# Starting the recurrent block's input product by halves of its contraction in a hybrid decoder kernel

## The chip, the cores and the metric

The kernel runs on one core of one Trainium2 chip. The metric is the device time of one execution in microseconds, as a median over runs. TensorE, VectorE, ScalarE, GpSimd and SyncE are written PE, DVE, ACT, POOL and SP, as in the profile; PEld is PE's weight load.

## The reference, cut to what matters

Two layers of width 1024 work on 256 positions in float32. Only the start of the first layer matters here:

```
mod = silu(c) @ ada_w[0] + ada_b[0]          # 6 * 1024 columns: sh1, sc1, g1, sh2, sc2, g2
h = rms_norm(x, g) * (1 + sc1) + sh1
xb, yb = split(h @ w_in)                     # 1024 -> 2 * 1024
xc = causal conv of width 4 over xb
r, i = sigmoid(xc @ ga + ga_b), sigmoid(xc @ gx + gx_b)   # 8 blocks of 128
a = exp(-8 * r * softplus(-lam));  b = sqrt(1 - a*a) * (i * xc)
hs = scan(a, b);  y = (hs * gelu(yb)) @ w_out
```

After it follow a dense SwiGLU, shared K/V and windowed attention, and an expert layer that takes the greater part of the time.

## The kernel before, in words

All engines have their programs written out by hand, and each works its instructions off strictly in order, waiting on counting semaphores. Most helpers on ACT and DVE (`then`) also wait for each instruction's own end before the next.

**Weights.** SP issues all weights as "units" of 2 MB in the order of the calls to `unit(...)`, through a ring of seven slots. Unit number u waits until unit u - 7 has been used (`last_use`), and behind a waiting unit everything on SP's queue waits. The first seven are the modulation units `ada` 0 to 3 (512 columns of `ada_w` each: shift, shift, scale, scale), `in` 0, `ada` 4 and `in` 1. Behind these SP issues six small loads, then the gate weights, `ada` 5 and 6, `in` 2, `ada` 7 and 8, `in` 3.

**Modulation.** For v below 4 PE multiplies the whole unit (`ada_as_row`), ACT copies the row sums out (`row_out`), PE folds them into four columns (`ada`), and DVE adds the bias into `mod` (`ada` on DVE). From v = 4 on DVE does the product in eight steps (`ada_chunks`). `affine` makes the factor (1 + scale) * g. ACT then writes H, chunk by chunk of 128 of the contraction (line 748). `keep_clock` issues matmuls whose result nobody reads.

**Input product.** `mix_in(T)` makes two of the eight column blocks of xb from all eight chunks of H (16 products of two matmul records each); T = 0, 1 read `in` 0 and T = 2, 3 `in` 1. `side_in(T)` makes yb in the same way from `in` 2 and `in` 3.

**Recurrence.** ACT's `first_tap(T)` takes two blocks out of PSUM, DVE's `conv(k)` adds the other three taps, PE's `gates(k)` makes both gate products of a block, for which two PSUM banks serve in turn: from k = 2 on it waits for `gate_free` of block k - 2, which ACT's `gate_acts(k)` signals with the second of its three activations. `decay(k)` on ACT takes the exponential and a square; it needs another activation table than the gates, and `table(...)` loads one. Before, ACT runs three decays, `first_tap(3)`, the fourth decay, then the table load and `gate_acts(4)`.

Of the kernel before, what the change touches and what calls it, by code (L numbers as in the profile page):

```python
# [27 lines left out]
ALU = mybir.AluOpType  # L28
ACT = mybir.ActivationFunctionType
# [20 lines left out]
UC = 512  # L50
# [22 lines left out]
def build(nc, x, c, positions, inv_freq, ada_w, ada_b, mix_norm, ffn_norm, a_w_in, a_conv_w, a_conv_b,  # L73
# [3 lines left out]
    with ctx:  # L77
# [256 lines left out]
        def cols_of(w, c0):  # L334
            src = w.rearrange("(k p) n -> p k n", p=P)[:, :, c0:c0 + UC]
            return [(lambda s: s[:, 0:KC * UC].rearrange("p (k n) -> p k n", k=KC), src)]
# [17 lines left out]
        def unit(name, parts, used_by):  # L354

            name_of[name] = len(units)
            units.append(parts)
            last_use.append(used_by)
# [16 lines left out]
        def ada_used(v):  # L375

            return (row_mm, v + 1) if v < ADA_ROWS else (ada_sum, ada_sum_at(v))
# [64 lines left out]

        ADA_LATE = [v for v in range(10, 10 + ADA_IN_DENSE) if ada_turn_at_step.get(v, DSTEPS) >= DSTEPS]

        def ada_unit(v):
            w, v0 = (ada_w[0], 0) if v < 12 else (kv_ada_w, 12) if v < 16 else (ada_w[1], 16)
            unit(("ada", v), cols_of(w, (v - v0) * UC), ada_used(v))

        def in_unit(i):
            unit(("in", i), cols_of(a_w_in[0], i * UC), (xb_full if i < 2 else yb_full, 2 * (i % 2) + 2))  # L450
# [1 line left out]
        def out_unit(i):  # L452
            unit(("out", i), cols_of(a_w_out[0], i * UC), (out_full, 2 * i + 2))

        for v in range(4):
            ada_unit(v)
        in_unit(0)
        ada_unit(4)
        in_unit(1)
        unit("gates", [  # L460
            (lambda s: s[:, 0:1024].rearrange("p (k n) -> p k n", k=8), a_ga_w[0].rearrange("b c d -> c b d")),
            (lambda s: s[:, 1024:2048].rearrange("p (k n) -> p k n", k=8), a_gx_w[0].rearrange("b c d -> c b d"))],
# [222 lines left out]
        def _(act):  # L685
            step = Signal(act_step)

            def then(ins, signal=None):

                s = signal or step  # L690
                s.up(ins)
                act.wait_ge(s.sem, s.n)
# [17 lines left out]
            def norm(q, affines, chunks=KC):  # L710
                table(ACT.Sqrt)
                for i in range(4):
                    act.wait_ge(x_new, 4 * q + i + 1)
                    then(nc.scalar.activation(B[:, 2 * i:2 * i + 2, :], xT[:, 2 * i:2 * i + 2, :], ACT.Square), sqs)
                act.wait_ge(stat_mm, q + 1)
                then(nc.scalar.activation(rms[:, :], stat_bank(q)[:, 0:SEQ], ACT.Sqrt, bias=eps[:, 0:1]), rmss)
                if q == 2:
                    for v in ADA_LATE:
                        ada_copy(v)
                if q == 3:  # L720
                    table(ACT.Exp)
                if affines:
                    act.wait_ge(mod_ready, q + 1)
                for dst, a0, sh0 in affines:
                    for k in range(chunks):
                        act.wait_ge(xn_done, 4 * q + k // 2 + 1)
                        then(nc.scalar.activation(dst[:, k, :], A[:, k, :], ACT.Identity, scale=aff[:, a0 + k:a0 + k + 1],
                                                  bias=mod[:, sh0 + k:sh0 + k + 1]), h_sig)
# [3 lines left out]
            def row_out(v):  # L732
                act.wait_ge(row_mm, v + 1)
                then(nc.scalar.activation(ada_acc(v), row_bank(v)[:, :], ACT.Copy), rd)

            norm(0, [])
            row_out(0)
            row_out(1)
            then(nc.scalar.activation(lru[:, 0, :], cols[:, CB_LAM:CB_LAM + 8], ACT.Abs), la)
            then(nc.scalar.activation(lru[:, 1, :], lru[:, 0, :], ACT.Exp, scale=-1.0), la)  # L740
            row_out(2)
            act.wait_ge(lam_d, 1)
            then(nc.scalar.activation(lru[:, 3, :], lru[:, 2, :], ACT.Ln), la)
            row_out(3)
            for k in range(KC):
                act.wait_ge(xn_done, k // 2 + 1)
                act.wait_ge(mod_ready, 1)
                then(nc.scalar.activation(H[:, k, :], A[:, k, :], ACT.Identity, scale=aff[:, k:k + 1],
                                          bias=mod[:, k:k + 1]), h_sig)

            table(ACT.Sigmoid)
            gf, ls, bt, yf = Signal(gate_free), Signal(lru_a), Signal(lru_beta), Signal(yb_free)
# [8 lines left out]
            def first_tap(T):  # L761
                act.wait_ge(xb_full, T + 1)
                for k in (2 * T, 2 * T + 1):
                    then(nc.scalar.activation(C[:, k, :], side_bank(T)[:, SEQ * (k % 2):SEQ * (k % 2) + SEQ],
                                              ACT.Identity, scale=cols[:, CB_CONVW + 24 + k:CB_CONVW + 25 + k],
                                              bias=cols[:, CB_CONVB + k:CB_CONVB + k + 1]), tp)
# [13 lines left out]
            first_tap(0)  # L780
            first_tap(1)
            act.wait_ge(lam_d, 2)
            for k in range(2):
                gate_acts(k)
            first_tap(2)
            for k in range(2, 4):
                gate_acts(k)
            for k in range(3):
                decay(k)
            first_tap(3)  # L790
            decay(3)
            table(ACT.Sigmoid)
            for k in range(4, KC):
                gate_acts(k)
# [245 lines left out]
        def _(dve):  # L1040
# [15 lines left out]
                                    bank[(0, 1, 6, 7)[i]][:, :].rearrange("p (a n) -> p a n", a=2)), xs)  # L1056
            ad, mr = Signal(ada_done), Signal(mod_ready)

            def affine(a0, sc0, g0, signal=None):
                then(v_.scalar_tensor_tensor(out=aff[:, a0:a0 + 8], in0=mod[:, sc0:sc0 + 8], scalar=1.0,  # L1060
                                             in1=cols[:, g0:g0 + 8], op0=ALU.add, op1=ALU.mult), signal)

            def gate(i, g0):
                then(v_.tensor_scalar(gate1[:, 8 * i:8 * i + 8], mod[:, g0:g0 + 8], 1.0, None, ALU.add))
# [20 lines left out]
            def ada(v):  # L1085

                dve.wait_ge(ada_mm, v + 1)
                total = ada_bank(v)[:, 0:4]
                if v in TURNED:
                    total = bank[2 + v % 2][:, P:2 * P].rearrange("p (j m) -> p j m", m=32)[:, :, 0]  # L1090
                then(v_.tensor_tensor(mod[:, 4 * v:4 * v + 4], total, cols[:, 4 * v:4 * v + 4], ALU.add), ad)
                if v == 3:
                    affine(0, 8, CA_MIX, mr)
                elif v == 5:
                    gate(0, 16)
                elif v == 9:
                    affine(8, 32, CB_FFN, mr)
                elif v == 11:
                    gate(1, 40)
                elif v == 15:  # L1100
                    affine(16, 56, CB_KVN)
                elif v == 19:
                    affine(24, 72, CA_MIX + 8, mr)
                elif v == 21:
                    gate(2, 80)
                elif v == 25:
                    affine(32, 96, CB_FFN + 8, mr)
                elif v == 27:
                    gate(3, 104)
# [10 lines left out]
            dve.wait_ge(cact_ready, 1)  # L1120
            ld = Signal(lam_d)
            norm(0)
            dve.wait_ge(lam_a, 2)
            then(v_.tensor_scalar(lru[:, 2, :], lru[:, 1, :], 1.0, None, ALU.add), ld)
            for v in range(ADA_ROWS):
                ada(v)

            then(v_.tensor_scalar(lru[:, 4, :], lru[:, 2, :], -1.0, None, ALU.add))
            then(v_.tensor_scalar(lru[:, 5, :], lru[:, 4, :], 0.0, None, ALU.is_equal))
# [6 lines left out]
            then(v_.tensor_scalar(lru[:, 6, :], cols[:, CB_LAM:CB_LAM + 8], -1.0, 0.0, ALU.mult, ALU.max))  # L1136
            then(v_.tensor_tensor(lru[:, 4, :], lru[:, 4, :], lru[:, 6, :], ALU.add))
            then(v_.tensor_scalar(s8, lru[:, 4, :], -LRU_C, None, ALU.mult), ld)
            ada_chunks(4)

            def angles():
                dve.wait_ge(misc_in, 96)
# [31 lines left out]

            for k in range(4):
                conv(k)
            ada(4)
            ada_chunks(5)
            for k in range(4, 6):
                conv(k)  # L1180
            ada_chunks(6)
            for k in range(6, KC):
                conv(k)
            ada(5)
            for k in range(4):
                gated(k)
# [335 lines left out]
        def _(pe):  # L1522
# [91 lines left out]
            ada_as_row(1)  # L1614
            keep_clock(bank[5][:, :], 4)
            ada(1)
            keep_clock(bank[5][:, :], 4)
            pe.wait_ge(row_done, 1)
            ada_as_row(2)
            keep_clock(bank[5][:, :], 4)  # L1620
            ada(2)
            keep_clock(bank[5][:, :], 12)
            pe.wait_ge(row_done, 2)
            ada_as_row(3)
            keep_clock(bank[5][:, :], 3)
            ada(3)
            keep_clock(bank[5][:, :], 4)

            def in_products(T, k, a, **how):

# [3 lines left out]

            def mix_in(T):

                if T:
                    for a in range(2):
                        for k in range(KC):
                            last = in_products(T, k, a, start=k == 0, stop=k == KC - 1)  # L1640
                else:
                    for k in range(KC):
                        pe.wait_ge(h_done, k + 1)
                        for a in range(2):
                            last = in_products(T, k, a, start=k == 0 and a == 0, stop=k == KC - 1, skip_group_check=True)
                last.then_inc(xb_full, 1)

            def side_in(T, halves=range(2)):

# [21 lines left out]
                return mm(out_half(a), w[:, k, i * P:(i + 1) * P], C[:, k, :], start=k == 0 and a % 2 == 0,  # L1671
                          stop=k == KC - 1, skip_group_check=True)

            mix_in(0)
            mix_in(1)
            for k in range(2):
                gates(k)
            ada(4)
            mix_in(2)
            for k in range(2, 4):  # L1680
                gates(k)
            mix_in(3)
            for k in range(4, 6):
                gates(k)
            ada(5)
            side_in(0, [0])
            for k in range(6, KC):
                gates(k)
            side_in(0, [1])
            side_in(1)  # L1690
            ada(6)
# [423 lines left out]
```

## Time and profile before

| | us |
|---|---|
| median of 3 runs | 1434.19 |
| lowest and highest run | 1433.49, 1435.07 |
| span of the profiled execution | 1433.3 |
| PE busy in it | 1397.1 (97%) |
| DVE busy | 417.0 (29%) |
| ACT busy | 292.6 (20%) |

The profiled execution's own device time is not recorded beside its span; the median of the runs lies 0.9 us above the span, which is taken for what lies around it. Times in the trace count from the start of the span. A timeline row reads: start, duration, engine, line, operation, output<-input, shapes, count, and in brackets the idle time before it with what ended it.

### The profile page before, as it was taken

Reading aid. Unit: us, or ns where it says so; the run is one execution under the profiler, and the core shown is the slowest. Engines: PE = TensorE matmul, PEld = TensorE weight load, DVE = VectorE, ACT = ScalarE, POOL = GpSimd, SP = SyncE. Lnnn points to the kernel's source line nnn. Section 1 sums busy time; section 2 is a strip of 40 time slices with the busy share of each in tenths; the row PEclk is TensorE's granted clock in tenths of the full one; section 3 lists DMA queues with packets and bytes.
Section 4 is the critical chain, followed back from the end, with each engine's and each line's share of the span. In section 5 each row is a group of like instructions: output and inputs, shape, how many; then the busy total and the mean of one; then the engine's idle time right before and its main releaser. Section 6 shows DMA issues by size and latency. Waiting matters only on the chain.

```text
span 1433.3 us, 33512 instructions
## 1 busy us (share of the span) xinstructions
PE 1397.1 (97%) x15569; PEld 1045.5 (73%) x15570; DVE 417.0 (29%) x759; ACT 292.6 (20%) x519; POOL 30.4 (2%) x50
## 2 busy tenths in 40 slices
PE   8999999999989999999999999999999999999997
PEld 4887999999537776667767766776776776776774
DVE  2795998987686310000000000000000000000000
ACT  3562444444435300110010010000000000001001
POOL 1000000000000020000000000000000000000000
PEclk9999999999998999999999999999999999999999
DMA  9999589999642369999999999999999999999991
GB/s 353 343 380 340 174 292 316 318 322 330 256 182 101 120 240 358 368 390 371 402 408 378 402 408 378 402 408 387 397 406 401 388 403 398 389 402 405 393 385 24
DMA packets 172830, 484.39 MB, mean 338 GB/s; under 512 B 6416, under 2 KB 33264, under 8 KB 172688
## 3 DMA queue, kind: packets, MB, share of 16 engines
q1 hardware_dynamic: 170288, 474.17, 87.2%
q0 software_dynamic: 1680, 5.90, 1.8%
q8 instruction: 124, 2.03, 0.6%
q10 hardware_dynamic: 720, 2.14, 0.4%
q14 instruction: 18, 0.15, 0.0%
HBM read 476.95 MB, written 5.24 MB: 336 GB/s over the span
## 4 chain that ended last, share of the span: by engine, by line
PE 92%; DVE 3%; SPq 3%; ACT 1%; issue 0%; DMA 0%; POOL 0%; ACTq 0%; DVEq 0%
PE psum L1961 36%; PE psum L1964 26%; PE psum L1717 5%; PE psum L1718 5%; PE psum L1719 5%; PE psum L1526 3%; PE psum L1633 3%; SPq L588 2%; PE psum L1829 2%; PE psum L1671 2%; PE psum L1763 1%; PE psum L1570 1%; DVE H L1082 1%; PE psum L1533 1%; PE psum L1782 0%; PE psum L1591 0%
## 5 line engine op out<-in xcount | busy, mean ns | idle before, releaser
L1964 PE MATMUL psum<-ring,xe 128*32 128x256 f32 x2688 | 591.4, 379 | 0.0
L1961 PE MATMUL psum<-ring,xe 128*32 128x512 f32 (+1 forms) x5376 | 590.0, 486 | 0.7 <-ACT xe L938 0.7
L1964 PEld LDWEIGHTS psum<-ring,xe 128*32 128x32 f32 x2688 | 292.9, 110 | 96.3
L1961 PEld LDWEIGHTS psum<-ring,xe 128*32 128x32 f32 x5376 | 219.9, 110 | 83.5 <-issue 5.2
L1964 PE MATMUL psum<-ring,hT 128*32 128x256 f32 x1152 | 256.1, 381 | 0.0
L1961 PE MATMUL psum<-ring,hT 128*32 128x512 f32 (+1 forms) x2304 | 255.6, 488 | 0.0
L1439 DVE TENSOR_TENSOR hs<-sg,psum 128x768 f32<-128x768 f32 x24 | 22.9, 954 | 646.3 <-PE psum L1964 646.3
L1964 PEld LDWEIGHTS psum<-ring,hT 128*32 128x32 f32 x1152 | 126.4, 110 | 41.1 <-issue 0.8
L1717 PE MATMUL psum<-fh,dhi 128*128 128x256 f32 x384 | 109.9, 286 | 3.7 <-DVE fl L1245 2.5
L1961 PEld LDWEIGHTS psum<-ring,hT 128*32 128x32 f32 x2304 | 94.0, 110 | 25.4 <-issue 1.1
L975 ACT ACTIVATE hT<-psum 128x768 f32<-128x768 f32 x24 | 19.4, 810 | 446.9 <-PE psum L1526 446.9
L1718 PE MATMUL psum<-fl,dhi 128*128 128x256 f32 x384 | 108.7, 283 | 0.0
L1719 PE MATMUL psum<-fh,dlo 128*128 128x256 f32 x384 | 108.6, 283 | 0.0
L817 ACT ACTIVATE dhi<-ring 128x1024 fp32r<-128x1024 f32 x72 | 75.9, 1060 | 90.8 <-PE psum L1719 86.5
L1211 DVE TENSOR_TENSOR dlo<-ring,dhi 128x1024 fp32r<-128x1024 f32 x72 | 88.2, 1225 | 7.3 <-ACT dhi L817 5.1
L1717 PEld LDWEIGHTS psum<-fh,dhi 128*128 128x128 f32 x384 | 73.6, 192 | 5.0 <-issue 3.5
L1718 PEld LDWEIGHTS psum<-fl,dhi 128*128 128x128 f32 x384 | 73.7, 192 | 0.0
L1719 PEld LDWEIGHTS psum<-fh,dlo 128*128 128x128 f32 x384 | 73.7, 192 | 0.0
L1082 DVE SCALAR_TENSOR_TENSOR sqb<-ring,cact,sqb 128x512 f32<-128x512 f32 x84 | 63.0, 750 | 2.2
L1633 PE MATMUL psum<-H,ring 128*128 128x256 f32 x256 | 56.6, 380 | 0.7 <-DMA ring<-in_a_w_in 0.7
L1717 PE MATMUL psum<-gh,dhi 128*128 128x256 f32 x192 | 55.4, 289 | 0.0
L1719 PE MATMUL psum<-gh,dlo 128*128 128x256 f32 x192 | 54.3, 283 | 0.0
(281 smaller groups left out, 1293.3 us busy)
## 6 DMA issues: line engine op xcount, KB each, us to landing
ring<-in_m_w_gu SPq DMA_DIRECT2D x96, 2048.0 KB, 14.7
ring<-in_m_w_down SPq DMA_DIRECT2D x56, 2048.0 KB, 14.6
ring<-in_ada_w SPq DMA_DIRECT2D x24, 2048.0 KB, 15.8
ring<-in_m_w_gu SPq DMA_DIRECT2D x32, 1024.0 KB, 12.0
ring<-in_f_w_gu SPq DMA_DIRECT2D x24, 1024.0 KB, 14.2
ring<-in_f_w_down SPq DMA_DIRECT2D x6, 2048.0 KB, 14.7
ring<-in_a_w_in SPq DMA_DIRECT2D x4, 2048.0 KB, 19.5
ring<-in_kv_ada_w SPq DMA_DIRECT2D x4, 2048.0 KB, 8.6
```

The source lines that it names most:

```text
L588: sp.dma_start(dst(ring[s]), src).then_inc(ring_full[s], 16)
L817: nc.scalar.activation(dhi[:, n % WB, :], dense_raw(t, part), ACT.Copy).then_inc(dhi_ready, 1)
L1082: then(v_.scalar_tensor_tensor(out=ada_acc(v), in0=w, scalar=cact[:, k:k + 1], in1=ada_acc(v), op0=ALU.mult, op1=ALU.add), asum if k == KC ...
L1211: v_.tensor_tensor(dlo[:, n % WB, :], dense_raw(*dense_steps[n]), dhi[:, n % WB, :].bitcast(F32), ALU.subtract).then_inc(dlo_ready, 1)
L1526: return nc.tensor.transpose(dst, src, i)
L1633: return mm(side_bank(T % 4)[:, SEQ * a:SEQ * a + SEQ], w[:, k, i * P:(i + 1) * P], H[:, k, :], **how)
L1671: return mm(out_half(a), w[:, k, i * P:(i + 1) * P], C[:, k, :], start=k == 0 and a % 2 == 0, stop=k == KC - 1, skip_group_check=True)
L1717: mm(o, hi, xs[0], start=start, stop=False, skip_group_check=True)
L1718: mm(o, hi, xs[1], start=False, stop=False, skip_group_check=True)
L1719: return mm(o, lo, xs[0], start=False, stop=stop, skip_group_check=True)
L1961: mm(banks[TB * j:TB * j + TB, c0:c0 + n], block(j, j), w[:, c0:c0 + n], start=first, stop=last, skip_group_check=True)
L1964: ins = mm(banks[TB * TBLKS:, 256 * r:256 * r + 256], block(TBLKS, r), w[:, 768:1024], start=first and r % 2 == 0, stop=last, skip_group_c ...
```

## The change

The second and third units change their content (`ada_at`: unit 1 now loads the first half of the scale, unit 2 the second half of the shift), so that after two units the factor and shift of the first four chunks are known. `in` 0 moves from the fifth to the third place, `in` 1 from the seventh to the sixth, `ada` 4 from the sixth to the seventh. ACT writes H in two halves, PE does the products of chunks 0 to 3 for T = 0 and T = 1 between the modulation rows, and the rest after them. `mix_in(2)` now stands ahead of `gates(0)` and `mix_in(3)` ahead of `gates(2)`; `ada(4)` and `ada(5)` move back. ACT runs `first_tap(2)` and `first_tap(3)` earlier and all four decays together. DVE does four convolutions ahead of `ada_chunks(4)`.

```diff
+        ada_at = lambda v: {1: 2, 2: 1}.get(v, v)
...
-        for v in range(4):
+        for v in range(2):
             ada_unit(v)
         in_unit(0)
+        for v in range(2, 4):
+            ada_unit(v)
+        in_unit(1)
         ada_unit(4)
-        in_unit(1)
         unit("gates", [
...
+            def first_h(half):
+                act.wait_ge(mod_ready, half + 1)
+                for k in range(4 * half, 4 * half + 4):
+                    act.wait_ge(xn_done, k // 2 + 1)
+                    then(nc.scalar.activation(H[:, k, :], A[:, k, :], ACT.Identity, scale=aff[:, k:k + 1],
+                                              bias=mod[:, k:k + 1]), h_sig)
+
             norm(0, [])
             row_out(0)
             row_out(1)
+            first_h(0)
...
             row_out(3)
-            for k in range(KC):
...
+            first_h(1)
...
             act.wait_ge(lam_d, 2)
+            first_tap(2)
             for k in range(2):
                 gate_acts(k)
-            first_tap(2)
+            first_tap(3)
             for k in range(2, 4):
                 gate_acts(k)
-            for k in range(3):
+            for k in range(4):
                 decay(k)
-            first_tap(3)
-            decay(3)
             table(ACT.Sigmoid)
...
+                c = 4 * ada_at(v)
+                then(v_.tensor_tensor(mod[:, c:c + 4], total, cols[:, c:c + 4], ALU.add), ad)
+                if v == 1:
+                    affine(0, 8, CA_MIX, mr, 4)
+                elif v == 3:
+                    affine(4, 12, CA_MIX + 4, mr, 4)
...
             for k in range(4):
                 conv(k)
+            ada_chunks(4)
+            for k in range(4, 6):
+                conv(k)
             ada(4)
             ada_chunks(5)
-            for k in range(4, 6):
+            for k in range(6, KC):
                 conv(k)
             ada_chunks(6)
-            for k in range(6, KC):
-                conv(k)
             ada(5)
...
             ada(1)
-            keep_clock(bank[5][:, :], 4)
-            pe.wait_ge(row_done, 1)
-            ada_as_row(2)
-            keep_clock(bank[5][:, :], 4)
-            ada(2)
             keep_clock(bank[5][:, :], 12)
-            pe.wait_ge(row_done, 2)
-            ada_as_row(3)
-            keep_clock(bank[5][:, :], 3)
-            ada(3)
-            keep_clock(bank[5][:, :], 4)
...
+            def mix_in_part(T, half):
+
+                for k in range(4 * half, 4 * half + 4):
+                    pe.wait_ge(h_done, k + 1)
                     for a in range(2):
...
-            mix_in(0)
-            mix_in(1)
+            mix_in_part(0, 0)
+            pe.wait_ge(row_done, 1)
+            ada_as_row(2)
+            mix_in_part(1, 0)
+            ada(2)
+            pe.wait_ge(row_done, 2)
+            ada_as_row(3)
+            keep_clock(bank[5][:, :], 3)
+            ada(3)
+            keep_clock(bank[5][:, :], 6)
+            mix_in_part(0, 1)
+            mix_in_part(1, 1)
+            mix_in(2)
             for k in range(2):
                 gates(k)
-            ada(4)
-            mix_in(2)
+            mix_in(3)
             for k in range(2, 4):
                 gates(k)
-            mix_in(3)
+            ada(4)
             for k in range(4, 6):
                 gates(k)
-            ada(5)
             side_in(0, [0])
             for k in range(6, KC):
                 gates(k)
+            ada(5)
             side_in(0, [1])
```

## Rows read from the trace of the kernel before

**Rows 1.** Page, part 4: the chain that ended last, by engine.

```profile
PE 92%; DVE 3%; SPq 3%; ACT 1%; issue 0%; DMA 0%; POOL 0%; ACTq 0%; DVEq 0%
```

**Rows 2.** That chain in order of time: start us, us, what.

```profile
4.63 5.26 SPq L588
9.93 5.25 SPq L588
...
46.45 5.50 DMA ring<-in_a_gx_w
...
72.94 3.56 PE psum L1633 x16
...
78.23 10.36 PE psum L1633 x48
88.59 0.79 PE psum L1591 x8
```

**Rows 3.** Transfers that SP issued at 4.63, 9.93 and 50.08: size, us to landing.

```profile
ring<-in_ada_w SPq DMA_DIRECT2D x1, 2048.0 KB, 19.5
...
ring<-in_ada_w SPq DMA_DIRECT2D x1, 2048.0 KB, 20.7
...
ring<-in_a_w_in SPq DMA_DIRECT2D x1, 2048.0 KB, 19.0
```

**Rows 4.** Timeline of SP's queue: the issue of `in` 2.

```profile
50.08 3.51 SPq L588 DMA_DIRECT2D ring<-in_a_w_in  x1
```

**Rows 5.** Timeline, 23 to 51 us: modulation rows, H and the first products.

```profile
23.45 1.02 PE L1533 MATMUL psum<-ones,ident 128*128 128x512 bf16 x4
...
28.08 2.75 PE L1533 MATMUL psum<-ones,ident 128*128 128x512 bf16 x12
...
30.80 1.92 PE L1579 MATMUL psum<-ring,dup 128*32 128x512 f32 x16
...
33.58 1.02 PE L1591 MATMUL psum<-ones,qw 128*128 128x1 f32 x8
...
35.19 5.03 ACT L748 ACTIVATE H<-A,mod,aff 128x256 f32<-128x256 f32 x8 [1.75 <-DVE aff L1060]
...
36.21 14.05 PE L1633 MATMUL psum<-H,ring 128*128 128x256 f32 x64 [0.72 <-DMA ring<-in_a_w_in]
```

**Rows 6.** Timeline of DVE: one modulation unit's steps, one pair of convolutions.

```profile
42.15 5.48 DVE L1082 SCALAR_TENSOR_TENSOR sqb<-ring,cact,sqb 128x512 f32<-128x512 f32 x7
...
47.67 3.07 DVE L1163 SCALAR_TENSOR_TENSOR C<-psum,cols,C 128x255 f32<-128x255 f32 x6
```

**Rows 7.** Timeline of ACT, 61 to 77 us: tap, table loads, decays, gates.

```profile
61.90 1.16 ACT L764 ACTIVATE C<-psum,cols 128x256 f32<-128x256 f32 x2 [5.57 <-PE psum L1633]
...
66.18 1.28 ACT L777 ACT_TABLE_LOAD   x1
...
67.48 0.51 ACT L777 ACTIVATE A<-A,lru 128x256 f32<-128x256 f32 x1
...
68.47 0.51 ACT L777 ACTIVATE A<-A,lru 128x256 f32<-128x256 f32 x1
...
72.70 1.28 ACT L702 ACT_TABLE_LOAD   x1
...
74.73 0.47 ACT L772 ACTIVATE G<-psum,cols 128x256 f32<-128x256 f32 x1
...
76.29 0.47 ACT L772 ACTIVATE G<-psum,cols 128x256 f32<-128x256 f32 x1
```

**Rows 8.** Timeline of PE: two long pauses in the attention stage.

```profile
409.65 0.66 PE L1526 MATMUL psum<-ident,qw 128*128 128x128 f32 x4 [2.67 <-DVE qw L1320]
...
431.52 0.66 PE L1526 MATMUL psum<-ident,qw 128*128 128x128 f32 x4 [3.09 <-DVE qw L1320]
```

**Rows 9.** Busy time in two stretches; after POOL's the granted clock, DMA share, GB/s.

```profile
52.00:128.00 76.00, 76.00 (x375) 67.58 (x376) 57.51 (x104) 39.43 (x70) 0.00 (x0) 1.00 1.02 367
430.00:450.00 20.00, 16.54 (x90) 12.68 (x92) 13.46 (x52) 11.75 (x40) 0.00 (x0) 0.74 0.45 179
```

More of the change, by code:

```diff
@@ L443, in build @@
         ADA_LATE = [v for v in range(10, 10 + ADA_IN_DENSE) if ada_turn_at_step.get(v, DSTEPS) >= DSTEPS]
+        ada_at = lambda v: {1: 2, 2: 1}.get(v, v)
         def ada_unit(v):
             w, v0 = (ada_w[0], 0) if v < 12 else (kv_ada_w, 12) if v < 16 else (ada_w[1], 16)
-            unit(("ada", v), cols_of(w, (v - v0) * UC), ada_used(v))
+            unit(("ada", v), cols_of(w, (ada_at(v) - v0) * UC), ada_used(v))
         def in_unit(i):
@@ L722, in norm @@
                 if affines:
-                    act.wait_ge(mod_ready, q + 1)
+                    act.wait_ge(mod_ready, q + 2)
                 for dst, a0, sh0 in affines:
@@ L744, in _ @@
             row_out(3)
-            for k in range(KC):
[L746 to L749, printed above, removed]
+            first_h(1)
             table(ACT.Sigmoid)
@@ L1057, in _, with affine @@
             ad, mr = Signal(ada_done), Signal(mod_ready)
-            def affine(a0, sc0, g0, signal=None):
-                then(v_.scalar_tensor_tensor(out=aff[:, a0:a0 + 8], in0=mod[:, sc0:sc0 + 8], scalar=1.0,
-                                             in1=cols[:, g0:g0 + 8], op0=ALU.add, op1=ALU.mult), signal)
+            def affine(a0, sc0, g0, signal=None, n=8):
+                then(v_.scalar_tensor_tensor(out=aff[:, a0:a0 + n], in0=mod[:, sc0:sc0 + n], scalar=1.0,
+                                             in1=cols[:, g0:g0 + n], op0=ALU.add, op1=ALU.mult), signal)
             def gate(i, g0):
@@ L1090, in ada @@
                     total = bank[2 + v % 2][:, P:2 * P].rearrange("p (j m) -> p j m", m=32)[:, :, 0]
-                then(v_.tensor_tensor(mod[:, 4 * v:4 * v + 4], total, cols[:, 4 * v:4 * v + 4], ALU.add), ad)
-                if v == 3:
-                    affine(0, 8, CA_MIX, mr)
+                c = 4 * ada_at(v)
[4 more added lines that the diff above has]
+                    affine(4, 12, CA_MIX + 4, mr, 4)
                 elif v == 5:
@@ L1122, in _ @@
             norm(0)
+            ada(0)
+            ada(1)
             dve.wait_ge(lam_a, 2)
             then(v_.tensor_scalar(lru[:, 2, :], lru[:, 1, :], 1.0, None, ALU.add), ld)
-            for v in range(ADA_ROWS):
-                ada(v)
+            ada(2)
+            ada(3)
             then(v_.tensor_scalar(lru[:, 4, :], lru[:, 2, :], -1.0, None, ALU.add))
@@ L1138, in _ @@
             then(v_.tensor_scalar(s8, lru[:, 4, :], -LRU_C, None, ALU.mult), ld)
-            ada_chunks(4)
             def angles():
@@ L1635, in mix_in @@
             def mix_in(T):
-                if T:
-                    for a in range(2):
[L1639 to L1646, printed above, removed]
+                for a in range(2):
+                    for k in range(KC):
+                        last = in_products(T, k, a, start=k == 0, stop=k == KC - 1)
+                last.then_inc(xb_full, 1)
+            def mix_in_part(T, half):
+                for k in range(4 * half, 4 * half + 4):
+                    pe.wait_ge(h_done, k + 1)
+                    for a in range(2):
+                        last = in_products(T, k, a, start=k == 0 and a == 0, stop=k == KC - 1, skip_group_check=True)
+                if half:
+                    last.then_inc(xb_full, 1)
             def side_in(T, halves=range(2)):
@@ L1672, in mix_out @@
                           stop=k == KC - 1, skip_group_check=True)
-            mix_in(0)
-            mix_in(1)
+            mix_in_part(0, 0)
+            pe.wait_ge(row_done, 1)
+            ada_as_row(2)
+            mix_in_part(1, 0)
+            ada(2)
+            pe.wait_ge(row_done, 2)
+            ada_as_row(3)
+            keep_clock(bank[5][:, :], 3)
+            ada(3)
+            keep_clock(bank[5][:, :], 6)
+            mix_in_part(0, 1)
+            mix_in_part(1, 1)
+            mix_in(2)
             for k in range(2):
                 gates(k)
-            ada(4)
-            mix_in(2)
+            mix_in(3)
             for k in range(2, 4):
                 gates(k)
-            mix_in(3)
+            ada(4)
             for k in range(4, 6):
                 gates(k)
-            ada(5)
             side_in(0, [0])
```

## The prediction, made before the changed kernel ran

> **What bounds the kernel now.** I read the page's chain first. PE carries 92% of it [rows 1], so what delays PE at the start is still there at the end, unless a later wait for something else swallows it. I then read the chain in order of time. Until 52.0 us it runs through SP's queue and the landing of the gate weights (46.45 + 5.50); from there PE is busy without a pause to 128 us (76.0 of 76.0 us) [rows 2, 9]. Thus the stage has two parts: up to 52 us PE lives from hand to mouth on arriving units, and behind 52 us every microsecond of PE's order counts. Next I took the landing of single transfers. The third unit lands at 4.63 + 19.5 = 24.1 us, the fourth at 9.93 + 20.7 = 30.6, and the fifth (`in` 0) ends PE's wait at 36.2 [rows 2, 3, 5]: one unit takes 5.6 to 6.5 us. `in` 2, which PE uses from 72.94 us, is issued at 50.08 and lands at 69.1 [rows 2 to 4]. So PE now has 3.8 us to spare on it, and no order of PE's work alone can bring that half of `side_in(0)` forward by more.
>
> The marker for the sum is the start of `side_in(0,[1])`, at 78.23 us in the profile [rows 2]. At this point the kernels before and after have done the same work but for `ada` results that nobody is waiting for, and what follows has the same order in both.
>
> **The change, part by part: PE up to the last xb product.** Nothing moves before the second `ada`, behind which keep-clock matmuls begin at 23.45. Twelve of them now take 2.75 us [rows 5], to 26.2. `in` 0, now third, has landed at 24.1. ACT begins H 1.61 us after an `ada` begins (35.19 - 33.58) and takes 0.63 a chunk (5.03 / 8) [rows 5]; the second `ada` begins 0.9 before the keep-clock, so the four chunks are written from 24.2 to 26.7, while PE needs one each 0.87. The eight products of `mix_in_part(0,0)` are 16 records at 0.217 (10.36 / 48) [rows 2], 3.5 us, to 29.7. PE then waits for the fourth unit and takes up the row at 30.7; a row costs 1.9 [rows 5], to 32.6. `mix_in_part(1,0)` ends at 36.1 and `ada(2)` at 36.9, at 0.79 each [rows 2]. The fifth unit is there by 36.2, so its row runs without a wait. Its `ada` begins 2.78 after the row does (33.58 - 30.80), at 39.7, and the second half of H has its first chunk at 39.7 + 1.61 + 0.63 = 41.9 [rows 5]. Six keep-clock matmuls fill this time. From 42.0 us PE runs the second halves (7.0), `mix_in(2)` (7.0), two gates (four products at 0.43, 1.73) and `mix_in(3)` (7.0), to 64.7 us. The gate weights, at 52.0, are no longer waited for.
>
> The early halves therefore do bring something: PE stands at 49.0 with work for which it had to wait until 50.3, and fills the pause before 52.0.
>
> **ACT from 64.7 us.** This is where I expect the loss. Before, ACT did three decays while PE made `mix_in(3)`, and `gate_acts(4)` came out early enough. Now both `mix_in` calls come first, so `first_tap(3)` and `gate_acts(2)`, `gate_acts(3)` start only when PE reaches the end of `mix_in(3)`; four decays and two table loads stand behind them, ahead of `gate_acts(4)`. The sum: start 0.1 after PE, 64.8. A tap and two `gate_acts` took 66.18 - 61.90 = 4.28, to 69.1. The table load up to the first exponential took 1.30 and each decay 0.99, four of them 3.96 [rows 7], to 74.35. From the load of the gate table to the end of the second activation of `gate_acts(4)` it is 74.73 + 0.47 - 72.70 = 2.50, to 76.85. The next gate comes free 76.29 - 74.73 = 1.56 later, at 78.4 [rows 7].
>
> **PE from 64.7 us.** Gates 2 and 3 go to 66.4, `ada(4)` to 67.2, gate 4 to 68.1. Gate 5 waits for the second activation of `gate_acts(3)`, at 69.1 - 0.54 = 68.55, and ends at 69.4. `in` 2 has landed at 69.1, so half of `side_in(0)` runs to 72.9. Gate 6 waits for ACT until 76.9: PE idles 4.0 us. Gate 7 waits until 78.4 and ends at 79.3. `ada(5)`, moved behind it, ends at 80.1. Against 78.23 that is 1.9 us late, if PE works at the same speed.
>
> **DVE and SP at nothing.** DVE's result of `ada(4)` comes at 67.4, `ada_chunks(5)` costs 0.5 + 5.48, and the last pair of convolutions 3.07 [rows 6]: block 6 is ready at 75.1, block 7 at 76.6. ACT's 76.9 and 78.4 cover both; without that cover gate 6 would still wait to 75.1. The lru steps and the first convolutions lie beside PE's products. On SP, `ada` 6 reuses the slot of `in` 0, so its issue waits for PE's 49.0, and `in` 2, `ada` 7 and the rest wait behind it. In the profile `in` 2 was issued at 50.08, after the issue of `ada` 6 had ended, so 49.0 moves nothing; if it cost 1 us, `in` 2 would land at 70.1 and eat 0.7 of the idle 4.0. The extra H `affine` of DVE and the content of units 1 and 2 are of the same size as before and cost nothing on the path.
>
> Behind the marker I see no other wait that grows. The scan on DVE begins later by about one `ada_chunks` (6.0), since `ada_chunks(5)` and `(6)` now follow the later gates, but between the marker and the first output product PE has 112 records of `side_in`, 24 us at 0.217 [rows 2].
>
> **The clock during the 4.0 us.** The granted clock is 1.00, its full level of 2.4 GHz, from 52 to 128 us [rows 9]. In the attention stage, PE paused 2.67 us and the clock held; it paused 3.09 us up to 431.52, with only small matmuls and transposes about it, and from 430 to 450 us the mean granted clock is 0.74. As the lower level is half, 1.2 GHz, that is 20 * 0.26 / 0.5 = 10.4 us at it [rows 8, 9]. The new pause of 4.0 us is longer than the one after which it fell, so I take it that it falls as the pause ends, at about 76.9. The trace has no pause of this kind between dense products, so I bound the price from both sides. If the clock rises as soon as products are dense again, only gates 6 and 7 (1.73 each in place of 0.86) and `ada(5)` (1.2 in place of 0.79) are slow: the marker is at 81.6, 3.4 late. If it stays low as long as in the row, to 87.3, half of the 5.7 us from 81.6 is lost as well, 2.85: 6.2 late. I take the middle, 4.8; the sum is 1434.2 + 4.8 = 1439.0 us, since the profiled span of 1433.3 has 0.9 around it to the median.
>
> The Trainium skill, page "TensorE: Matmul & The Clock Gate", section "Why this matters for your kernels", tells writers to keep PE's idle gaps between bursts of matmuls short, because a long one sends the clock back to half. By that rule the sum is the 1439.0; by the row of the shorter pause alone it would be 1436.1. That rule, the trace agrees with at 3.09 us.
>
> **The rivals.**
> *The clock holds.* For it: 2.67 us of idling did nothing [rows 8], and the pause lies between dense stretches of PE. Against it: it is half as long again. The time is 1434.2 + 1.9 = 1436.1, between 1435.2 and 1437.0 for errors of 1 us in the ACT and PE sums.
> *ACT does not hold gate 6.* If ACT's chain ends by 72.6 (it would have to be 4.3 us shorter than its rows), the landing of `in` 2 ends last: 69.1 + 3.5 + 1.73 + 0.79 = 75.1 against 78.23, a gain of 3.1, 1431.1. This is the faster side, and its limit. Each row of ACT speaks against it.
> *The early half does not start early.* If `in` 0 in third place came only with the fourth unit, the first eight products would follow the row at 32.6 and all behind it move by 3.5: 1439.6 with the clock held. The landing at 24.1 of a unit of the same size speaks against it [rows 3].
>
> **How the numbers follow.** Chances: the clock falls 0.50, it holds 0.32, ACT does not hold PE 0.08, no early start 0.05, something else 0.05. 0.2% or 2.9 us is about what a measurement of this kernel tells from no change. Slower by more: 0.50 + 0.05 + 0.02 of the rest, 0.57. Within: 0.32, 0.02 of the third case, 0.03 of the rest, 0.37. Faster: 0.06. Prediction 1439.0. The range goes from 1434.6, below the held clock with its error, to 1440.9, above the long low stretch (1440.4); it leaves out the gain and half of the rest. The likeliest case alone spans 1437.6 to 1440.4.
>
> **What would show it.** Products at 26 us, a row at 30.7, no wait for the gate weights; the last xb product near 64.7; gate 6 released by ACT near 76.9 after about 4 us of idling; `side_in(0,[1])` at 80 (clock full) to 82 with clock 0.5 about it. Gate 6 earlier than 75 would make the ACT part wrong; a clock of 1.00 in 76 to 86 us the clock part; a later `in` 2 than 70 the SP part.

## The result and the profile after

The changed kernel takes 1438.05 us (median of 18 runs, 1436.16 to 1441.13) against 1434.34 for the kernel before on the same chips (18 runs): a ratio of 1.003, interval 1.0023 to 1.0038, 3.7 us slower. The forecast was 1439.0, slower. The profiled execution has a span of 1437.6 us, 4.3 more than the one before. Its own device time is 1439.39, so what lies around a span is 1.8 us (1.7 to 2.1 in all these runs) and not the 0.9 taken above; this execution was 1.3 us slower than its kernel's median, and the one of before, with 1.8 around its span, 0.8 slower. For the difference the medians' 3.7 us is the better figure.

The chain of work that ended last, in the changed kernel (start us, us, what), answers to [rows 2] and [rows 7]:

```profile
30.71 1.92 PE psum L1591 x16
32.63 3.65 PE psum L1635 x16
...
42.13 13.97 PE psum L1635 x64
...
57.82 6.92 PE psum L1635 x32
64.83 0.57 ACT C L772
...
69.12 1.28 ACT L785
...
73.92 0.42 ACT B L786
...
76.39 0.48 ACT G L780
77.01 1.19 PE psum L1668 x2
...
82.26 12.33 PE psum L1635 x48
94.59 0.79 PE psum L1603 x8
95.38 13.92 PE psum L1635 x64
```

From 30.7 to 64.7 us the chain is PE's (L1635 is the input product). Then it leaves PE: a tap, two `gate_acts`, a table load, four decays, another table load and the first two of the three activations of `gate_acts(4)` stand between the end of `mix_in(3)` and gate 6 at 77.01. This is the queue on ACT which the prediction added up, and here it is in the chain itself. From gate 6 on the chain is PE again, and the marker, `side_in(0,[1])`, stands at 82.26 in place of 78.23 [rows 2]. `side_in(2)` starts at 95.38; in the trace of before that line reads:

```profile
89.38 13.92 PE psum L1633 x64
```

The loss of 6.0 us is complete here. How PE saw it, in its timeline of the changed kernel:

```profile
69.64 3.62 PE L1635 MATMUL psum<-H,ring 128*128 128x256 f32 x16
77.01 1.19 PE L1668 MATMUL psum<-C,ring 128*128 128x256 f32 x2 [3.75 <-ACT G L780]
```

The pause is 3.75 us long. Behind it two matmul records of a gate take 1.19 us, where before the pause the same form took 0.67: the clock. Busy time in stretches of 2 us (columns as in [rows 9], the granted clock behind POOL):

```profile
72.00:74.00 2.00, 1.26 (x6) 0.76 (x4) 1.92 (x3) 1.87 (x5) 0.00 (x0) 1.00 1.05 386
74.00:76.00 2.00, 0.00 (x0) 0.00 (x0) 1.86 (x5) 1.94 (x4) 0.00 (x0) 0.92 1.06 389
76.00:78.00 2.00, 0.99 (x3) 0.84 (x4) 1.86 (x5) 1.87 (x5) 0.00 (x0) 0.50 1.05 388
...
84.00:86.00 2.00, 2.00 (x6) 1.63 (x5) 1.83 (x6) 1.87 (x5) 0.00 (x0) 0.52 1.05 385
86.00:88.00 2.00, 2.00 (x11) 1.76 (x10) 1.90 (x4) 1.89 (x5) 0.00 (x0) 1.00 1.05 386
```

Worked out from the 0.92 and the 0.52, the clock was at its lower level, 1.2 GHz, from about 75.7 to 85.9, some 10.2 us. It fell while PE was still idle, and PE was busy without a break from 77.01 on; dense `side_in` products filled the last 3.6 us.

Of the 6.0 us, 4.3 are left in the span, though neither kernel does anything different in the later stages. On the way the difference first grows. The first two lines are of the trace before, the others of the changed kernel:

```profile
143.77 0.36 PE L1717 MATMUL psum<-fh,dhi 128*128 128x256 f32 x1 [2.47 <-DVE fl L1245]
146.00:150.00 4.00, 4.00 (x36) 4.00 (x35) 3.80 (x11) 2.33 (x5) 0.00 (x0) 1.00 0.87 273
```

```profile
149.77 0.36 PE L1732 MATMUL psum<-fh,dhi 128*128 128x256 f32 x1 [2.48 <-DVE fl L1257]
150.00:154.00 4.00, 4.00 (x23) 4.00 (x23) 3.93 (x11) 1.48 (x4) 0.00 (x0) 0.59 1.10 348
417.12 1.12 PE L1538 MATMUL psum<-ident,qw 128*128 128x128 f32 x4 [2.67 <-DVE qw L1332]
416.00:421.00 5.00, 3.88 (x9) 2.17 (x10) 4.72 (x9) 0.60 (x1) 0.00 (x0) 0.66 0.00 0
```

Behind the same pause of 2.5 us the clock held before and fell in the changed kernel. The products at 417.12 are those at 409.65 in [rows 8], now 7.5 us later, so 1.5 us have come on top. Here the clock fell again, behind the pause of 2.67 us over which it held before. Further on in the attention stage, where the clock falls in the trace of before too [rows 8, 9], the 1.5 us are given back: the same products start at 444.52 before and at 450.66 in the changed kernel, 6.1 later. The 1.7 us that are then lost from the difference belong to the expert stage. PE's list products there (32 matmuls of two columns) ran in both executions, and the clock fell behind them in the one of before alone. Before, then the changed kernel, the stretches just behind these products:

```profile
562.00:566.00 4.00, 4.00 (x34) 1.91 (x37) 0.33 (x2) 0.00 (x0) 0.00 (x0) 0.57 1.03 411
```

```profile
568.00:572.00 4.00, 4.00 (x58) 2.50 (x61) 0.32 (x2) 0.00 (x0) 0.00 (x0) 1.00 1.03 412
```

At half speed for 0.86 of 4 us (4 x 0.43 / 0.5 = 3.4 us), PE lost 1.7 us there. Such falls in later stages come in some traces and not in others, so a single span can hide or add a microsecond or two. In what follows the start of `side_in(2)` (89.4 before, 95.4 after) is the sharper measure, and the ratio tells what is left of it.

### The profile page after: what moved, and what is told of

It is laid out like the page before. It is cut to its first block, busy times and chain, and to the rows that moved or that the text cites. A ratio compares the mean times of both kernels' runs of the same rounds, so it can differ in the third digit from the quotient of the medians.

```text
span 1437.6 us, 33509 instructions
## 1 busy us (share of the span) xinstructions
PE 1399.5 (97%) x15563; PEld 1049.0 (73%) x15564; DVE 417.1 (29%) x760; ACT 292.7 (20%) x519; POOL 30.5 (2%) x50
## 4 chain that ended last, share of the span: by engine, by line
PE 92%; DVE 3%; DMA 1%; ACT 1%; SPq 1%; issue 0%; POOL 0%; ACTq 0%; DVEq 0%
PE psum L1976 36%; PE psum L1979 25%; PE psum L1732 5%; PE psum L1733 5%; PE psum L1734 5%; PE psum L1635 4%; PE psum L1538 3%; PE psum L1844 2%; PE psum L1676 2%; DMA ring<-in_ada_w 1%; PE psum L1778 1%; PE psum L1582 1%; DVE H L1089 1%; PE psum L1545 1%; PE psum L1603 1%
## 5 line engine op out<-in xcount | busy, mean ns | idle before, releaser
L1635 PE MATMUL psum<-H,ring 128*128 128x256 f32 x256 | 58.6, 389 | 0.0
L1635 PEld LDWEIGHTS psum<-H,ring 128*128 128x128 f32 x256 | 49.7, 196 | 8.2 <-issue 0.8
```

What stands on the lines that cost most here:

```text
L1635: return mm(side_bank(T % 4)[:, SEQ * a:SEQ * a + SEQ], w[:, k, i * P:(i + 1) * P], H[:, k, :], **how)
```

## The experiments

Each ran beside the kernel before on the same chip, in five rounds. Expectations are quoted as they were recorded.

**The changed kernel again.** No edit, for a second trace.

> The changed kernel once more, for a second trace of it. Theory: the pause of 3.8 us at 73 to 77 us stands in each execution, and the clock falls in it in most of them: gate 6 near 77.0, clock 0.5 behind it, side_in(2) 4 to 6 us later than before (89.4); ratio 1.003. If the clock falls in some executions alone, side_in(2) may stand at 91.3 to 91.7 with the clock at 1.00, as where the pause was filled.

Ratio 1.003 (1.0019 to 1.004). Its chain has the same two lines within 0.1 us:

```profile
77.08 1.19 PE psum L1668 x2
...
95.39 13.92 PE psum L1635 x64
```

Both traces of the changed kernel show the pause and the fall, so neither is an accident of the first. The later falls are in both as well (0.59 in 150 to 154 us, 0.66 in 416 to 421).

**The pause filled.** Undoes the clock's fall and leaves ACT's queue as it is.

```diff
             side_in(0, [0])
+            pe.wait_ge(ada_done, 4)
+            keep_clock(bank[3][:, :], 15)
             for k in range(6, KC):
                 gates(k)
```

> The changed kernel, with 15 keep-clock matmuls into an unused PSUM bank (3.4 us) on PE ahead of gate 6. Theory: the pause of PE costs 1.9 us as idle time and the rest of the loss is the clock that falls in it. Then the granted clock is 1.00 from 74 to 90 us, side_in(0,[1]) starts near 80.1 (82.3 in the changed kernel's trace, 78.2 before), side_in(2) near 91.2 in place of 95.4, and the time is some 1.9 us above the kernel before, 1436.2, ratio 1.0013. Rival, the clock plays no part and what is lost comes from waiting alone: markers and time stay as in the changed kernel, ratio 1.003.

Ratio 1.0021 (1.0012 to 1.003). The chain, and the clock of the stretch:

```profile
80.40 10.47 PE psum L1635 x48
...
91.65 13.92 PE psum L1635 x64
```

```profile
74.00:78.00 4.00, 3.47 (x16) 1.56 (x13) 3.73 (x8) 3.81 (x8) 0.00 (x0) 1.00 1.05 386
...
145.00:150.00 5.00, 3.95 (x23) 3.98 (x24) 4.90 (x13) 1.82 (x6) 0.00 (x0) 0.72 1.09 354
```

Matmuls that nobody reads, in a pause that stays as long, move `side_in(2)` from 95.4 to 91.65. So 3.7 us of the 6.0 were the clock and 2.3 the waiting. The rival without a clock falls. The ratio came out above the 1.0013 that I expected, and its interval overlaps the changed kernel's, so it is the marker that shows the cause. In this trace, too, the clock fell behind the pause of 2.47 us, at about 147 us. That doesn't explain the ratio, for the whole span of this trace, 1434.8, is only 1.5 us above the one of before; what does is open.

**Gates ahead of the decays.** Takes away ACT's queue in front of gate 6.

```diff
-            for k in range(2, 4):
+            for k in range(2, KC):
                 gate_acts(k)
-            for k in range(4):
-                decay(k)
-            table(ACT.Sigmoid)
-            for k in range(4, KC):
-                gate_acts(k)
-            for k in range(4, KC):
+            for k in range(KC):
                 decay(k)
```

> The changed kernel, with ACT alone put in another order: gate_acts 2 to 7, then all eight decays, with one table change less each way. Theory: gate 6 waits for the four decays and two table loads. Then its release moves from 76.9 to about 75.1, where DVE's convolution of block 6 ends last, the pause shrinks from 3.8 to some 2 us, the clock stays at 1.00, side_in(0,[1]) starts near 78.4 and the time is that of the kernel before within 0.1%, 1434.5. Rival, the pause comes from in 2 landing late or from DVE: gate 6 is not released earlier, ratio 1.003. Rival, ACT's later decays now delay the scan: mix_out would start later than its products allow, above 103.5.

Ratio 1.0013 (1.0004 to 1.0022). The chain, PE's timeline and the clock:

```profile
94.64 13.92 PE psum L1630 x64
```

```profile
75.24 0.67 PE L1663 MATMUL psum<-C,ring 128*128 128x256 f32 x2 [1.93 <-issue]
...
76.79 1.19 PE L1663 MATMUL psum<-C,ring 128*128 128x256 f32 x2 [0.40 <-issue]
```

```profile
76.00:78.00 2.00, 1.60 (x5) 1.05 (x4) 1.89 (x4) 1.44 (x3) 0.00 (x0) 0.54 1.05 387
...
86.00:88.00 2.00, 2.00 (x10) 1.73 (x9) 1.90 (x4) 1.87 (x5) 0.00 (x0) 0.90 1.05 387
```

Gate 6 came at 75.24, as the theory said, so ACT's queue was what held it. But the clock, which I expected to hold, fell all the same in this trace. By the 0.54 it was low from about 76.2 on, after 1.93 us of idling and before the pause of 0.40 us, which begins at 76.4. `side_in(2)` started at 94.64. Half of the expectation is a miss: my reading that a pause has to reach some 3 us is wrong. The execution that was traced is the slowest of the eleven of this run (1440.68 us, median 1436.28), so the fall need not be in all of them.

**That short pause filled.** Eight keep-clock matmuls into the same unused bank ahead of gate 6, in the kernel of the last run.

> The run with gate_acts ahead of the decays (its pause of 1.9 us lies from 73.3 to 75.2, and the clock was at half from 76 to 86), with eight keep-clock matmuls (1.8 us) into an unused bank in that pause. Theory: even that short pause, with the short one behind gate 6, let the clock fall, and the fall is the whole loss of that run at side_in(2), 94.6. Then the clock stays at 1.00, side_in(0,[1]) starts at 78.4 to 78.6, side_in(2) near 89.7, ratio 1.000. Rival, gates ahead of the decays cost something of their own: side_in(2) above 91 with the clock at 1.00.

Ratio 1.0002 (0.999 to 1.0014), clock 1.00, and

```profile
90.07 13.92 PE psum L1630 x64
```

against 94.64: 4.6 us between these two traces, for a clock that fell behind 1.93 us of idling. The ratios of all runs differ by less, 0.0011 or 1.6 us, and their intervals overlap.

**Gates and convolutions first.** In addition, DVE's last convolutions stand ahead of its modulation work, and PE's `ada(5)` behind `side_in(0)`.

```diff
-            for k in range(4, 6):
+            for k in range(4, KC):
                 conv(k)
             ada(4)
             ada_chunks(5)
-            for k in range(6, KC):
-                conv(k)
             ada_chunks(6)
...
-            ada(5)
             side_in(0, [1])
+            ada(5)
```

> As the run with gate_acts ahead of the decays, and in addition DVE does the last two convolutions ahead of ada 4 and its chunks, and PE does ada(5) behind side_in(0). Theory: with ACT and DVE out of the way PE is bound by its own order and by the landing of in 2 at 69.1. Then no pause of PE above 0.6 us from 42 us on, second half of side_in(0) from about 74.8, side_in(2) near 86.8 in place of 89.4 before, and the time 2.6 us below the kernel before, 1431.7, ratio 0.998. Rival, in 2 or in 3 lands late because SP now waits longer for slots: a wait of PE for a transfer takes the place of the pause, ratio 1.000 or more.

Ratio 0.9985 (0.9976 to 0.9994): 1432.75 us, faster than both kernels. The chain:

```profile
74.95 3.45 PE psum L1628 x16
...
86.99 13.92 PE psum L1628 x64
```

`side_in(2)` starts 2.4 us earlier than before, once no other engine's order holds PE up. How much of this the halves bring, the last run tells. The longest pause of PE in 64 to 90 us is the 0.45 ahead of gate 5.

**Products in the pause.** The smallest mend of the changed kernel, on PE alone.

```diff
-            side_in(0, [0])
+            side_in(0)
             for k in range(6, KC):
                 gates(k)
             ada(5)
-            side_in(0, [1])
```

> The changed kernel with one move on PE: the second half of side_in(0), 3.45 us of products that need only in 2, stands ahead of gates 6 and 7 and so in the pause; ACT and DVE as in the changed kernel. Theory: the pause is a matter of order alone. Gate 6 still comes at 76.9 and gate 7 at 78.5, the longest pause is 0.6 us, the clock stays at 1.00 from 44 to 100 us, and side_in(2) starts at 91.65 - 3.45 = 88.2 (89.4 before, 95.4 in the changed kernel), ratio 0.999. Rival, ACT's chain shows again further down: gate_acts 6 and 7 and the later decays delay the scan, and mix_out starts later than its products allow (after 102.2), ratio 1.000 or more.

Ratio 0.9996 (0.9984 to 1.0008), 1433.67 us, clock 1.00 to 110 us. The chain:

```profile
88.26 13.92 PE psum L1635 x64
102.18 13.81 PE psum L1676 x64
```

ACT's queue is as long as before; it no longer matters, because 3.45 us of products lie beside it, and the output products follow without a wait. The rival of a later loss on the scan falls. What was 6.0 us late is now 1.1 early, though the time can't be told from the kernel before.

**The early halves alone.** PE and ACT from gate 0 on in the order of the kernel before, the rest as changed.

```diff
             mix_in_part(1, 1)
-            mix_in(2)
             for k in range(2):
                 gates(k)
-            mix_in(3)
+            mix_in(2)
             for k in range(2, 4):
                 gates(k)
             ada(4)
+            mix_in(3)
...
-            first_tap(2)
             for k in range(2):
                 gate_acts(k)
-            first_tap(3)
+            first_tap(2)
...
-            for k in range(4):
+            for k in range(3):
                 decay(k)
+            first_tap(3)
+            decay(3)
```

> One part of the change alone: units, H and the first products by halves as in the changed kernel, DVE as in it, but PE and ACT in the order of the kernel before from gate 0 on (mix_in(2) behind gates 0 and 1, mix_in(3) behind gates 2 and 3, three decays ahead of first_tap(3)). Theory: the halves alone bring nothing, since PE stands at 49.0 and then waits for the gate weights until 52.0, as before. Side_in(0,[1]) starts at 78.0 to 78.3, clock 1.00, ratio 1.000. Rival, the early halves bring their own gain: up to 1.3 us. Rival, the loss sits in the first part (units and modulation): ratio 1.003.

Ratio 1.0014 (1.0002 to 1.0026); I had expected 1.000. PE's wait for the gate weights, and its clock behind it:

```profile
52.21 1.22 PE L1669 MATMUL psum<-C,ring 128*128 128x256 f32 x2 [2.93 <-DMA ring<-in_a_gx_w]
```

```profile
52.00:54.00 2.00, 1.79 (x4) 1.51 (x5) 1.89 (x4) 0.00 (x0) 0.00 (x0) 0.53 1.03 393
54.00:56.00 2.00, 2.00 (x7) 1.60 (x6) 1.89 (x4) 1.50 (x4) 0.00 (x0) 0.62 1.06 393
```

PE was done earlier and waited longer for the same transfer, 2.93 us in place of 1.74. The clock fell for 3.4 us, and `side_in(0,[1])` started at 80.06.

**The same with that wait filled.** Twelve keep-clock matmuls ahead of gate 0.

> The early halves alone, with 12 keep-clock matmuls (2.7 us) into an unused bank ahead of gate 0, in the wait for the gate weights. Theory: without them the clock fell in this wait, and that is the whole loss of the run with the halves alone (side_in(0,[1]) at 80.1 against 78.2). Then it starts at 78.2 to 78.4, clock 1.00 from 44 to 90 us, ratio 1.000. Rival, the loss is in the order of work: marker at 79 or later with the clock at 1.00.

Ratio 1.000 (0.9991 to 1.001), and the chain stands where it stood before the change, to the hundredth:

```profile
78.23 10.36 PE psum L1636 x48
...
89.38 13.92 PE psum L1636 x64
```

So the halves alone gain nothing, because the gate weights land at 52.0 either way, and the loss of the run before this one was the clock.

**The late order alone.** Units and first products as before the change, PE, ACT and DVE in the changed order from gate 0 on.

```diff
+            mix_in(2)
             for k in range(2):
                 gates(k)
-            ada(4)
-            mix_in(2)
+            mix_in(3)
             for k in range(2, 4):
                 gates(k)
-            mix_in(3)
+            ada(4)
...
```

> The other part alone: units and first products as in the kernel before, but PE, ACT and DVE in the order of the changed kernel from gate 0 on. Theory: PE ends the products of T = 0 and 1 at 50.3 and mix_in(3) at 66.0, 1.3 later than in the changed kernel; ACT releases gate 6 at 78.1 after a pause of 4 us; side_in(0,[1]) at 81.4 if the clock holds and 83 to 85 if it falls. Ratio 1.002 to 1.005. Rival, the loss belongs to the units' new order: ratio 1.000.

Ratio 1.0056 (1.0041 to 1.007), from six runs. The chain:

```profile
36.64 20.99 PE psum L1632 x96
...
97.82 13.92 PE psum L1632 x64
```

`side_in(2)` started 8.4 us later than before: the loss lies in this part. That is 2.4 more than in the changed kernel, and not all of it is what the halves hide: the first product came 0.4 later in this trace than in [rows 5], and gate 6, after the same pause of 3.75 us, only 1.5 later than in the changed kernel (78.53). The size is above the range that I gave.

**The late order, mended, without the halves.** The last kernel with gates ahead of the decays and the convolutions first.

> The units and first products of the kernel before, with the late order in which gate_acts stand ahead of the decays and the last convolutions ahead of ada 4. Theory: of the 2.4 us by which side_in(2) came earlier where both were done with the early halves, 1.3 are those of the halves and 1.1 those of the order. Then side_in(2) starts near 88.3, no pause of PE above 0.6 us from 37 to 100 us, ratio 0.999. Rival, the halves bring nothing even there: side_in(2) at 87.0, ratio 0.9985. Rival, the order brings nothing: 89.4, ratio 1.000.

Ratio 0.9999 (0.9987 to 1.0011). The chain:

```profile
36.89 20.99 PE psum L1625 x96
...
88.80 13.92 PE psum L1625 x64
```

`side_in(2)` at 88.80 lies between two of the values that I had named (88.3 with the halves worth 1.3, 89.4 with the order worth nothing). But in this trace H, and with it the first product, came late: 36.89 in place of 36.21 [rows 5], and from there PE has no pause above 0.45 us. Without these 0.7 us `side_in(2)` would stand at 88.1. By this estimate the order is worth some 1.3 us and the halves some 1.1, the distance to the 86.99, near what I had expected. How far the start of H moves from run to run was not followed up.

## Why the prediction was right, point by point

**PE up to the last xb product.** Right: the first products at 25.82 (26.2), which rules out the rival of no early start, the row at 30.71 (30.7), second halves at 42.13 (42.0), `mix_in(3)` ending at 64.74 (64.7). From that row to the end of `mix_in(3)` PE did not wait, for the gate weights or anything else.

**ACT.** Right: gate 6 at 77.01 (76.9), with the table load at 69.12 (69.1) and the end of the decays at 74.34 (74.35) on the way. Two runs confirm that it is the queue and not a transfer: with another order on ACT gate 6 came at 75.24, and with products in the pause the queue cost nothing.

**SP and `in` 2.** Right: SP issued it at 50.05, to landing it took 18.9, 68.95 in all (69.1). The rival of a late `in` 2 is out.

**DVE.** Right: where ACT's cover was taken away, gate 6 waited for block 6 until 75.24 (75.1); DVE's last two convolutions ran from 73.62 to 76.69 there.

**Idle time of the pause.** 3.75 us (4.0). With the clock kept the marker stood at 80.40, 2.2 late (1.9).

**The clock.** It fell, as I took to be likelier. The size of this term was too low: 3.7 us at `side_in(2)` against the 2.9 in the sum, close to the upper bound of 4.3 that came from the long low stretch; it was low for 10.2 us (10.4). The lower bound did not come about, for the clock stayed low through 3.6 us of dense products. One term of it had no row behind it: `ada(5)` at the lower level, which I put at 1.2, took 1.50 (80.76 to 82.26). The reason that I gave for the fall was wrong. I argued that 4.0 us is longer than the 3.09 after which the clock fell, with 2.67 as the pause that it survived. But in one trace it fell behind 1.93 us of idling, it held over 2.47 and 2.67 us before and fell behind the same two pauses in both traces of the changed kernel, and it fell behind products of two columns on which PE is shown busy all the time. So the direction was right here without the rule that I took it from. Which pause lets the clock fall these runs don't say; the length of the pause alone does not.

The Trainium skill, page "TensorE: Matmul & The Clock Gate", section "Why this matters for your kernels", asks for short idle gaps between bursts. The measured direction agrees: with the pause of 1.93 us filled, `side_in(2)` came 4.6 us earlier. As a limit on a single pause it does not agree: the pauses of 1.93, 2.47 and 2.67 us behind which the clock fell here are all shorter than the page's limit, and the measurement decides.

**The sum.** 4.8 was forecast, 6.0 stood at `side_in(2)`, 4.3 in the span and 3.7 in the medians. The difference between 6.0 and 4.3 is what falls of the clock in later stages added and took away; the largest is the one in the expert stage that the trace of before has and both traces of the changed kernel lack. Whether the changed kernel always lacks it is open. That the median came within 1.0 us of the forecast is therefore in part luck: the two terms of the sum were too small together by 1.2 us (2.3 and 3.7 in place of 1.9 and 2.9), and later stages, of which the forecast said nothing, took more than that back.

**The rivals.** The clock holding would have given 1436.1; with the clock kept by force 1436.72 was measured. The limit of a gain, `side_in(0,[1])` at 75.1, was reached (74.95) by the run with gates and convolutions first, in which `ada(5)`, 0.79 of the 75.1, stands behind it.

## What to carry to other kernels

Work moved forward on one engine pays only as far as the order of work on the other engines behind it allows: here PE's products came earlier, and an ACT queue that had been hidden beside them came out. When two blocks of long work are put ahead of a hand-over, list what the other engines now do one after the other behind them, table loads included, and look for work that needs none of it to lie in between: moving one call was enough to take the loss away. And price each new pause of PE twice, as idle time and as half clock behind it.

## What the runs showed of the hardware that was not expected

The granted clock fell to half behind pauses of PE of 1.93, 2.93 and 3.75 us. It held over pauses of 2.47 and 2.67 us in the trace of before and fell behind the same two in both traces of the changed kernel (0.59 in 150 to 154 us, 0.66 in 416 to 421). The low stretch was 3.4 us long in the run with the early halves alone (4 us at 0.53 and 0.62), where gates filled it, and 10.2 us in the changed kernel, where two gates, `ada(5)` and 3.6 us of dense products did. What sets its length these runs don't show. Two executions of the changed kernel agreed within 0.1 us at every line compared, falls of the clock included, while the trace of before has other falls in the later stages.
